# One hybrid decoder layer on eight cores: the start in smaller pieces, LRU gates as 64x64 products inside projections, moved splits, attention in whole tiles

**Profiler page.** The page is one execution under the profiler, slowest core; times in us unless marked ns, Lnnn a source line. Parts: engine busy times, 40 slices in busy tenths (PEclk is TensorE's granted clock), DMA queues, the critical chain, the costliest instruction groups (busy, mean ns, idle before and its releaser), DMA issues.

```text
span 436.3 us, 6599 instructions; the slowest of 8 cores (428.8 to 436.3 us)
## 1 busy us (share of the span) xinstructions
PE 391.4 (90%) x2610; PEld 346.9 (80%) x2610; DVE 262.3 (60%) x447; ACT 160.2 (37%) x272; POOL 169.3 (39%) x121
## 2 busy tenths in 40 slices
PE   5799999449897992599999999999989999999995
PEld 4589888326764892598998989889979999999993
DVE  1693899499997899961142331233146656666564
ACT  3693011771818700425021312052324443433335
POOL 3799199927099397058500395600000000000000
PEclk8889999868996997599999999999999999999999
DMA  6983712200604175010036999970887799999601
GB/s 158 333 266 104 228 50 104 96 1 14 226 3 143 53 282 196 2 48 2 2 93 244 323 318 332 345 275 10 285 284 184 263 302 333 318 321 313 233 2 49
DMA packets 23070, 77.89 MB, mean 179 GB/s; under 512 B 3680, under 2 KB 4096, under 8 KB 22912
## 3 DMA queue, kind: packets, MB, share of 16 engines
q1 hardware_dynamic: 22176, 74.59, 51.9%
q10 hardware_dynamic: 864, 2.88, 1.8%
HBM read 76.94 MB, written 0.52 MB: 178 GB/s over the span
## 4 chain that ended last, share of the span: by engine, by line
PE 66%; DVE 24%; ACT 2%; DMA 2%; POOL 2%; issue 2%; SPq 1%; DVEq 0%; ACTq 0%
PE ps L587 27%; PE ps L1026 7%; PE ps L930 5%; PE ps L785 5%; DVE lru_xc L1304 4%; PE ps L651 4%; PE ps L899 3%; DVE bsum L1409 3%; PE ps L595 3%; PE ps L577 3%; DMA raw_own<-wstream 2%; DVE lru_ix L1326 2%; PE ps L959 2%; DVE small L1350 1%; PE ps L857 1%
## 5 line engine op out<-in xcount | busy, mean ns | idle before, releaser
L460 POOL TENSOR_TENSOR w_lo<-raw_own,w_hi 128x1024 fp32r<-128x1024 f32 x20 | 53.9, 2694 | 1.7
L455 POOL TENSOR_SCALAR w_hi<-raw_own 128x1024 fp32r<-128x1024 f32 x21 | 29.4, 1399 | 28.5 <-PE ps L577 19.1
L587 PEld LDWEIGHTS ps<-ht,raw_gla 128*128 128x128 f32 x272 | 33.1, 199 | 2.8 <-issue 2.3
L587 PE MATMUL ps<-ht,raw_gla 128*128 128x128 f32 (+1 forms) x272 | 33.4, 284 | 2.1 <-DVE gate L1602 2.1
L587 PE MATMUL ps<-ht,raw_h 128*128 128x130 f32 (+1 forms) x288 | 33.8, 275 | 0.0
L587 PEld LDWEIGHTS ps<-ht,raw_h 128*128 128x128 f32 x288 | 33.3, 191 | 0.3
L587 PEld LDWEIGHTS ps<-ht,raw_own 128*128 128x128 f32 x272 | 31.9, 191 | 0.6
L587 PE MATMUL ps<-ht,raw_own 128*128 128x130 f32 (+1 forms) x272 | 32.2, 275 | 0.0
L1220 ACT ACTIVATE conv<-gate,par 128x128 f32<-128x128 f32 x22 | 10.8, 493 | 41.5 <-DVE gate L1602 41.4
L587 PE MATMUL ps<-h_own,raw_h 128*128 128x130 f32 x64 | 10.5, 339 | 13.4 <-ACT vT L1136 13.4
L455 POOL TENSOR_SCALAR w_hi<-raw_gla 128x1024 fp32r<-128x1024 f32 x7 | 7.3, 1047 | 39.1 <-DMA raw_gla<-wstream 39.1
(11 more groups left out here) (278 smaller groups left out, 1033.6 us busy)
## 6 DMA issues: line engine op xcount, KB each, us to landing
raw_own<-wstream SPq DMA_DIRECT2D x54, 512.0 KB, 5.8
raw_gla<-wstream SPq DMA_DIRECT2D x39, 512.0 KB, 6.8
raw_h<-wstream SPq DMA_DIRECT2D x28, 512.0 KB, 6.0
x<-xT SPq DMA_DIRECT2D x7, 512.0 KB, 13.4
raw_own<-xtok SPq DMA_DIRECT2D x7, 512.0 KB, 3.4
raw_h<-wstream ACTq DMA_DIRECT2D x4, 512.0 KB, 4.9
mem_raw<-memT SPq DMA_DIRECT2D x1, 1024.0 KB, 5.2
raw_own<-wstream SPq DMA_DIRECT2D x2, 384.0 KB, 10.1
```

The lines of the kernel that those rows point to most:

```text
L455: pool.tensor_scalar(w_hi[:, i % SPLIT, :], raw(n)[:, :], 1.0, 1.0, ALU.mult, ALU.mult).then_inc(s_hi["pool"], 1)
L460: pool.tensor_tensor(w_lo[:, SPLIT_AT[n] % SPLIT, :], raw(n)[:, :], w_hi[:, SPLIT_AT[n] % SPLIT, :].bitcast(F32), ALU.subtract).then_inc(s ...
L587: mm = pe.matmul(out, w[:, k * P:(k + 1) * P], rhs(k), start=(i == 0), stop=(i == KT - 1))
```

**Starting point.**

- median of 2 runs shown: 444.0 us (437.71 and 450.29)
- profiled execution, slowest core: 438.06 us, span 436.3 us
- spans of the eight cores: 428.8 to 436.3 us, granted clock 0.940 to 0.955
- busy: PE, DVE, ACT, POOL: 391.4, 262.3, 160.2, 169.3 us
- share of the chain that ended last: PE 66%, DVE 24%, ACT, DMA, POOL and issue 2% each
- transfers: 77.89 MB, mean 179 GB/s

**Computes.**

```python
h = rmsnorm(x, g_mix); u = h @ w_in
q, k, v, og, gk_lr, xr, xg = split(u)          # 256,256,512,512,16,512,512
glog = log_sigmoid(gk_lr @ w_gk + b_gk) / 16   # GLA: decay per channel
o = gla(q, k, v, glog)                         # 4 heads, key width 64, value width 128
y_gla = rmsnorm_head(o) * silu(og)
xc = causal_conv4(xr)                          # LRU
r, i = sigmoid(blockdiag(xc, w_a) + b_a), sigmoid(blockdiag(xc, w_x) + b_x)   # 8 blocks 64x64
log_a = -8 * r * softplus(-lam)
y_lru = scan(exp(log_a), sqrt(1 - exp(2*log_a)) * i * xc) * gelu(xg)
x = x + concat(y_gla, y_lru) @ w_mix_out
x = x + cross_attention(rmsnorm(x), rmsnorm(mem)) # 4 heads of 256
gate, up = split(rmsnorm(x) @ w_ffn_in)
x = x + (silu(causal_conv3(gate)) * up) @ w_ffn_out
return rmsnorm(x)
```

**Modification.**

**Front.** The weights of slots 0 and 1 come in three pieces of 256, 256 and 512 columns instead of 256 and 768; the second pieces are issued behind x tile 1, the last behind x tile 3. 16 warm-up products instead of 9. Each x tile has its own buffer of squares, so ACT no longer waits for DVE's sum, and DVE adds them three tiles late. `diag` is gone: PE multiplies a broadcast column of `srec` by `ident`, eight products of 128 columns. Softplus of `lambda` stands in DVE's front, between the first operations on x.

**Gates.** `gates(t, half)` takes the unsplit `xc`: four f32 products of 64x64, one per gate and block, that lie in different quarters of the array; the second gate's blocks are written crosswise, so ACT takes its sigmoid in two operations of 64 partitions. The calls stand inside the windowed projections, between tiles k. POOL's splits of `xc` and of the gate weights go.

**GLA.** gk's weights stand twice on the partitions, so both logits are products of 64 rows, paired. The decay sums run backwards in two scans of 894 and two of 128 on `gk_b` and `gk_a`; the 16 scans, the tails and their subtraction go. Exponentials are taken in place in `bsum` and multiplied by k into `kd`. Level operations take both halves at once. The state products of two heads alternate.

**Memory.** ACT makes squares and the product with `g_mem` (`gm`); keys are plain f32 products and no longer split ("xk" leaves `SPLIT_KINDS`); `m_hi`, `m_lo` are made behind the last token tile.

**Attention and norms.** Scores are for 128 whole tokens (heads 0 to 3) and one part of 4 x 32 rows for the two halo tokens, instead of two halves of 65. The squares of the two inner norms are added one by one as they come; the FFN's are summed on PE behind the first up tile. GeLU comes early and `recurrence` multiplies by it, instead of one product behind.

**Order.** gk and k0 come ahead of og 2, 3 and q. SP issues the value tiles, behind a wait for the last of `BIG`. POOL's split of ("k", 1) waits for three recurrences, that of ("xv", 0) for `y_gla`.

```diff
-FIRST_COLS = 2 * P
-WARM_UP = 9
+PIECES = (slice(0, 2 * P), slice(2 * P, 4 * P), slice(4 * P, D))
+WARM_UP = 16
...
-SPLIT_KINDS = ("xr", "gk", "k", "xk", "xt", "xv", "out")
+SPLIT_KINDS = ("xr", "gk", "k", "xt", "xv", "out")
...
             for n in range(3, N_SLOTS):
-                if ORDER[n][0] != "v":
-                    slot(n)
+                if ORDER[n] == ("v", 0):
+                    sp.wait_ge(s_big, len(BIG))
+                slot(n)
...
-                pe.wait_ge(s_xcs, u + 1)
-                pe.wait_ge(s_bds, 2)
-                if u:
-                    pe.wait_ge(s_sig, 2 * u)
+                pe.wait_ge(s_xc, t + 1)
+                pe.wait_ge(s_bd, 64)
                 for g in range(2):
-                    for m, (w, h) in enumerate(((bd_hi[:, g, :, :], b["xc_hi"]), (bd_hi[:, g, :, :], b["xc_lo"]),
-                                                (bd_lo[g], b["xc_hi"]))):
-                        mm = pe.matmul(ps[:, 4 + g, :], w[:, t, :], h[:, hs], start=(m == 0), stop=(m == 2))
+                    if u:
+                        pe.wait_ge(s_sig, 2 * u - 1 + g)
+                    for h in range(2):
+                        rows, to = LRU_ROWS[h], LRU_ROWS[h ^ g]
+                        mm = pe.matmul(ps[to, 4 + g, :], bd[rows, g, t, :], b["xc"][rows, hs], start=True, stop=True)
...
-            big(("xr", 2))
             pe.wait_ge(s_rstd, 2)
+            big(("xr", 2), {4: lambda: gates(0, 0), 6: lambda: gates(0, 1)})
             own(("og", 0))
-            gates(0, 0)
+            gates(1, 0)
             own(("og", 1))
-            gates(0, 1)
-            big(("xr", 3))
+            big(("xr", 3), {2: lambda: gates(1, 1)})
...
+                    for odd in range(2):
+                        h, rows = 2 * j + odd, slice(DK * odd, DK * odd + DK)
+                        mm = pe.matmul(ps[rows, 6, j * P:(j + 1) * P], khT[:, k, h * DK:(h + 1) * DK],
+                                       raw(SLOT["v", h])[:, k * P:(k + 1) * P], start=(k == 0), stop=(k == KT - 1))
...
-                for c in range(NC):
-                    cs = slice(c * CH, (c + 1) * CH)
-                    step(dve.tensor_tensor_scan(bsum[:, j, cs], ones[:, :], gk_b[:, j, cs], 0.0, ALU.mult, ALU.add))
+                dve.tensor_tensor_scan(bsum[:, j, 0:end][:, ::-1], gk_b[:, j, 1:end + 1][:, ::-1],
+                                       gk_a[:, j, 1:end + 1][:, ::-1], 0.0, ALU.add, ALU.subtract).then_inc(s_ex_in, 1)
```

More of the change, by code:

```diff
@@ L558, in _ @@
                     lo(n)
-                for stage in after.get(ORDER[n], ()):
-                    stage()
+                if ORDER[n] == ("xt", PRE - 1):
+                    memory()
         @block.tensor
@@ L571, in ready @@
                     pe.wait_ge(*loaded(n))
-            def step(out, n, k, act_hi, act_lo, first, last, cols):
-                ws = slice(k * P, (k + 1) * P)
-                for m, (w, h) in enumerate(((w_hi, act_hi), (w_hi, act_lo), (w_lo, act_hi))):
-                    mm = pe.matmul(out, w[:, SPLIT_AT[n] % SPLIT, ws], h[:, k, cols], start=first and m == 0,
-                                   stop=last and m == 2)
-                return mm
             def project(out, n, rhs, order=range(KT), before=None):
@@ L588, in project, with project_window @@
                 return mm
-            def project_window(out, n, before=None):
+            def project_window(out, n, between):
                 for k in range(KT):
+                    if k in between:
+                        between[k]()
                     ws = slice(k * P, (k + 1) * P)
@@ L597, in project_window, with big @@
                 return mm
-            def big(key):
+            def big(key, between={}):
                 u, n = BIG_AT[key], SLOT[key]
@@ L720, in _ @@
             mm.then_inc(s_mssq, 1)
+            own(("og", 2))
+            own(("og", 3))
+            gate_logits()
+            own(("q", 0))
+            own(("q", 1))
             big(("k", 1))
@@ new lines, in terms, with rest @@
+            def terms(divisors):
+                for d in divisors:
+                    step.settle()
+                    step(dve.tensor_tensor(sm[6], sm[6], sm[5], ALU.mult))
+                    step.settle()
+                    step(dve.tensor_scalar(sm[6], sm[6], 1.0 / d, None, ALU.add))
+            def rest(k, hs, count):
+                dve.wait_ge(s_hhi, count)
+                dve.scalar_tensor_tensor(a_lo[:, k, hs], x[:, k, hs], col("g_mix", k), a_hi[:, k, hs].bitcast(F32),
+                                         ALU.mult, ALU.subtract).then_inc(s_h, 1)
@@ new lines, in add_squares @@
+            def add_squares(k):
+                dve.wait_ge(s_sq, k + 1)
+                if k > 1:
+                    dve.wait_ge(s_acc, k - 1)
+                dve.tensor_tensor(acc[:, :], squares[k][:, :], acc[:, :], ALU.add).then_inc(s_acc, 1)
+            terms((13, 11, 9, 7))
+            rest(0, slice(0, HALF), 1)
+            rest(0, slice(HALF, S), 2)
+            terms((5, 3, 1))
+            step(dve.tensor_scalar(sm[7], lam, -1.0, 0.0, ALU.mult, ALU.max))
+            step.settle()
@@ new lines, in _ @@
+            step(dve.scalar_tensor_tensor(sm[8], sm[4], 2.0, sm[6], ALU.mult, ALU.mult))
+            rest(1, slice(0, S), 3)
+            step.settle()
+            step(dve.tensor_tensor(sm[9], sm[8], sm[7], ALU.add))
+            step.settle()
+            step(dve.tensor_scalar(sm[10], sm[9], 4.0, None, ALU.mult))
+            step.settle()
+            dve.tensor_scalar(sm[11], sm[9], -8.0, None, ALU.mult).then_inc(s_spd, 1)
+            for k in range(2, KT):
+                rest(k, slice(0, S), k + 2)
+                if k >= 4:
+                    add_squares(k - 3)
@@ L1371, in _ @@
                               ALU.add).then_inc(s_msum, 1)
+            dve.wait_ge(s_marks, 16)
+            dve.wait_ge(s_gelu, 1)
+            recurrence(0)
+            branch(2)
+            for i in range(2):
+                evacuate_own(("og", i), og[:, i, :])
             recurrence(1)
@@ L1455, in _ @@
             dve.tensor_tensor(qe[:, :, 1:], qe[:, :, 1:], own_q, ALU.mult).then_inc(s_qe, 1)
-            for i in range(1, 4):
-                key(i)
-            dve.wait_ge(s_ex, 4)
+            key(2)
+            key(3)
+            dve.wait_ge(s_ex, 5)
             for L, m in enumerate(LEVELS):
```

519 lines of the change are left out of this document (235 added, 284 removed).

**Outcome.** New time over old: 0.898, so faster.

The changed kernel takes 392.9 us (median of 11 runs, 390.0 to 395.4 but for one of 432.3), the kernel before 438.6 us in the same measurement (median of 10 runs). The ratio is 0.898, with a 95% interval of 0.893 to 0.903: faster by 10%. The forecast was 397 us, 387 to 412. The profiled execution took 393.8 us; its slowest core spans 391.9 us, against 436.3.

A forecast was written before the change was run, and what follows sets the result against it. DVE was taken to pace the first half, PE's work the second. First token and key product 35.6 us earlier, then +1.2, -1.35, -1.1 and -4.0: -40.9 from 438.06 gives 397 us, range 387 to 412.

The forecast's parts named there:

- What bound the kernel: Whole kernel: DVE sets the pace up to about 180 us; behind it the time is the sum of PE's work.
- The front: Kernel start: last front product at 33.5 us instead of 38.66, ("xr", 2) at 44.3 instead of 49.08.
- The gate call: LRU gates: four 64x64 products partly overlap, 2.35 us a call; eight calls 18.8, plus 1.5 for switching.
- rival (b): Small products do not overlap: gates +8.9, logits +1.1, state +1.35, edges +1.1; 409.5 us, chance 0.20.
- the two signs named for this step: Gate calls: 2.0 to 2.6 us a call would show the forecast right, 3.4 would show no overlap.
- Gate logits, state, edges: Small products in GLA and attention: logits 2.35 us, state products 5.99 to 4.6, edge scores 3.46 serial or 2.35.
- Rival (d): Small products overlap fully (1.73 us a call, state -3, edges -2.2) and the front gains 6; 387 us, chance 0.10.
- From the keys to the token products: PE from the second key projection's end at 129.2 us to the first token and key product at 158.3.
- Does DVE or ACT hold it up?: First half: PE arrives 2 to 5 us after DVE; token splits, from 148 us, are hidden by 10 us.
- Nothing needs them before the transposes: Decay sums on DVE: they end near 135 us, are needed only at 153, so 18.5 us are off the path.
- The margins of the LRU stage: LRU stage: PE needs the branches 2 to 5 us after DVE has them; sigmoids hidden by under 1 us.
- The second half: After the first token and key product: keys +1.2 us, state -1.35, scores -1.1, FFN norm wait -4.0, the rest unchanged.

The follow-up runs named there:

- scans_four: Changed kernel with each of the two long cumulative sums of the decay run four times instead of once; median span +9.8 us.
- softplus_late: Changed kernel with the softplus operations moved from VectorE's first 15 us back behind the second convolution branch; median span +9.9 us.
- lev_early: Changed kernel with the levels' exponential and multiplications put ahead of the own-value and key tile 3 evacuations; 388.9 us in the one run without a disturbed core.

**Why the forecast held, and where its steps were off.**

**What bound the kernel: right.** The first half was DVE's, the second PE's work; one DVE part moved in the kernel before gives 6.5 us, and added DVE work in the changed one costs time past a few us of slack: 9.8 us for 11.8 in "scans_four", 9.9 for some 7.5 in "softplus_late".

**The front: right in the slowest core**, 33.65 and 44.39 for 33.5 and 44.3; other cores lie 2 us before to 3 behind. The wait for split weights was to go; 0.9 us of 2.17 remained.

**The gate call: mis-sized.** I put 2.35 us, between 1.73 and 3.46. It measured 1.2 (9.8 / 8, a wait of one call included). I let at most two products run at once; four ran, as 3.65 against 1.2 shows. With switching this term was 20.3 us and should have been about 10: k1 ended at 120.25, not 129.2. Full overlap of four, not of two, was the missing rival, and rival (b) was wrong on all its terms. Of the two signs named for this step neither came: 2.0 to 2.6 us a call, or 3.4.

The rule that I weighed (the Trainium skill, TensorEngine Tiling (Array Packing), Restrictions and Gotchas: different row tiles cannot access one bank at the same time) did not show as time: two row halves write one bank in every call, to different partitions. The Trainium skill, TensorE: Matmul & The Clock Gate, Part 3, puts the span of packed products at one product's time and some 4 ns for each further tile; an estimate by that rule, with 0.865 us for one product, is 0.88 us a call, and the 1.02 and 1.09 measured lie near it.

**Gate logits, state, edges: mis-sized the same way.** 1.92 for 2.35; 3.64 for 4.6; 1.00 for 2.35. Rival (d) has 1.73 a call, which would also be the logits' price, 3.0 for the state and 1.3 for the edges (6.91 - 2.2 less the whole tiles' 3.46): the logits and the state lie between it and the forecast, the edges and the gates beat it.

**From the keys to the token products: right but for a wait.** 158.3 - 129.2 = 29.1 us forecast; 154.11 - 120.25 = 33.9 measured, 4.4 of it the wait for the keys' low parts, so 29.5 without it. The step that failed is "Does DVE or ACT hold it up?": it followed DVE up to 135 us and stopped, though the levels' multiplications stand behind it and the token splits, which the prediction put at 145 to 148 and which came from 137.7 on, fall beside them.

**"Nothing needs them before the transposes": wrong, without cost.** The second key projection's bank is needed first, near 127.2, and was free at 122.3. DVE reached the sums at 116.6. At the 123 of the forecast the bank would have come some 1.5 us late (an estimate: 122.3 + 6.4 against 127.2).

**The margins of the LRU stage: right in kind.** One wait of some 1 us, at the fourth gate call, and it was ACT's. PE was busy for 19.89 of 20 us from 60 to 80, but not "over 19 of 20 us from 60 on": 15.56 from 140 to 160.

**The second half.** Keys +1.2 as forecast. The norm: 289.97 - 261.12 = 28.85 from the first output product of the attention to the gate tile's end, against 32.88 in the kernel before: -4.0, as forecast. State and scores together -4.8 for -2.45. Against that stand 1.3 us for the sum behind the mix and 1.45 us because 24 products behind the 4.4 us wait took 4.51 instead of 3.06, with a granted clock of 0.91 over 140:160 and of 0.50, the lower level, from 155 to 157. The sum is 1.2 - 4.0 - 4.8 + 1.3 + 1.45 = -4.9; measured from the token products to the end: 391.9 - 154.1 = 237.8 against 436.3 - 193.9 = 242.4, so -4.6.

In all: -39.8 - 4.6 = -44.4 us of span, forecast -40.9. That the number came so close is luck in part, as errors of opposite sign made it so: 10 us too much for the gates and 2.4 for state and scores, against some 8 us of waits (4.4, 1.45, 1.3 and 1.2 at the fourth gate call) and of half rate behind them that I had not seen. The range of 387 to 412 leaned to the wrong side: rival (b) had twice the chance of (d). The first token and key product at 154.11 lies before the 155 to 162 that were named as the sign.

**Two readings of rows.** The line of the earlier trace rows shows the clock dropping in the first half only; the drop near 323 us is in the table by stretches (0.91 from 320 to 340). The scan of 2.3 us stands in the earlier trace rows, not in the earlier trace rows. Neither changes the sum.

**What was taken apart.** Experiments of their own have the quadrants (some 3 us against plain products), the alternating state products (2.4), the front's pieces (1.6 to 2.7) and the softplus (6.5 in the kernel before). The other parts, POOL's splits of `xc`, the two long scans, the plain keys, the whole-tile scores and the norm, are read from the traces and were not tried alone.

**What to carry to other kernels.**

Send neighbouring small products of TensorE to different parts of the array. Four 64x64 ones then took 1.02 us, and 3.65 in one quadrant; for pairs the order of the loop decided, 3.7 or 6.1 us for the same 64 records, though for the edge products it did not. When POOL works beside DVE, price each DVE operation with two inputs in SBUF at up to the length of POOL's operation (0.28 becomes 2.4 us) and put many short ones elsewhere, or replace them by one reduction. With eight cores look at the spans of all of them: "lev_early" moved the median by 0.4 us and left no span above 387.0, where 21 of 92 had been.

**What the hardware showed that I had not expected.**

**DVE beside POOL depends on the operation, not on its length.** Multiplications and additions of two SBUF tiles lasted to the end of POOL's operation (0.28 to 2.44 us), and so did 8-element ones in the kernel before. Two inputs are not the whole rule: a TENSOR_SCALAR of 128x4 with one input took 1.00 us for 0.17 in "softplus_late", to the end of POOL's operation beside it. Operations with one input in PSUM did not (the mix's updates took 0.28 between two stretched additions), nor did the reductions to any extent (2.04 to 2.13 us; in the gate stage 3.79 beside a split and 3.64 without). The Trainium skill, Advanced Engine Details and Errata, VectorE Performance Modes, says that GpSimd shares VectorE's second SBUF port and that GpSimd instructions and VectorE's two-port ones block each other. These rows agree that the two block each other; most of the operations held here are float32 ones with two inputs in SBUF.

**Four 64x64 float32 products of 512 columns took 1.02 us**, with two row halves writing one bank. One alone in a quadrant takes 29.2 / 32 = 0.91.

**A wait of 4.4 us cost 5.9**: behind it 24 products ran 4.51 us for 3.06, the first half of them at a granted clock of 0.50. In "softplus_late" a wait of 8.0 us, 7.0 more than in the changed kernel, went with 9.9 us, and in "scans_four" one of 7.6 us with 9.8.
